# The last weight chunk of a two-block model on one core: sixteen transfers of eight partitions each in place of one of 128 partitions

### What is the reference?

```python
def expert_choice_ffn(h, router, w_gate, w_up, w_down):
    B, S, D = h.shape
    cap = CAPACITY_FACTOR * S // N_EXPERTS              # 32 tokens
    aff = jax.nn.softmax(jnp.einsum('bsd,de->bse', h, router).astype(jnp.float32), axis=-1)
    vals, idx = lax.top_k(aff.transpose(0, 2, 1), cap)
    xg = jax.vmap(lambda hb, ib: hb[ib])(h, idx)
    hid = jax.nn.silu(jnp.einsum('becd,edf->becf', xg, w_gate)) * jnp.einsum('becd,edf->becf', xg, w_up)
    y = jnp.einsum('becf,efd->becd', hid, w_down) * vals[..., None].astype(h.dtype)
    return jax.vmap(lambda ib, yb: jnp.zeros((S, D), yb.dtype).at[ib.reshape(-1)].add(yb.reshape(-1, D)))(idx, y)

...
        x = x + expert_choice_ffn(rms_norm(x, norm_ffn[l]), router[l], exp_gate[l], exp_up[l], exp_down[l])
    return rms_norm(x, norm_final)
```

### What was edited?

The last chunk is brought by sixteen transfers of 8 partitions (64 KB) each, issued one after another by SyncE, all into the same slot and adding to the same semaphore; TensorE's wait for that chunk is raised by 16 x 15. All other chunks are as before.

```diff
+LAST_PARTS = 16
...
         if j == 0:
-            self.pe.wait_ge(self.s.filled[slot], 16 * fill)
+            self.pe.wait_ge(self.s.filled[slot], 16 * fill + 16 * (LAST_PARTS - 1) * (self.mine == NCHUNKS - 1))
...
-        e.dma_start(m.slots[slot], dram["weights"][c]).then_inc(s.filled[slot], 16)
+        if c < NCHUNKS - 1:
+            e.dma_start(m.slots[slot], dram["weights"][c]).then_inc(s.filled[slot], 16)
+            continue
+        for part in range(LAST_PARTS):
+            rows = slice(part * P // LAST_PARTS, (part + 1) * P // LAST_PARTS)
+            e.dma_start(m.slots[slot][rows, :], dram["weights"][c][rows, :]).then_inc(s.filled[slot], 16)
```

### What did one profiled run look like?

The page is one execution under the profiler, slowest core; times in us unless marked ns, Lnnn a source line. Parts: engine busy times, 40 slices in busy tenths (PEclk is TensorE's granted clock), DMA queues, the critical chain, the costliest instruction groups (busy, mean ns, idle before and its releaser), DMA issues.

```text
span 1558.0 us, 29183 instructions
## 1 busy us (share of the span) xinstructions
PE 1392.1 (89%) x12700; PEld 1092.6 (70%) x12700; DVE 803.8 (52%) x1745; ACT 290.8 (19%) x706; POOL 76.0 (5%) x97
## 2 busy tenths in 40 slices
PE   8999999999999999999999999999986676677665
PEld 6778999997789999988777788878642232233223
DVE  6896999896649987656655745342310000000001
ACT  2552100012322000112433533210100000000001
POOL 0240000000000000010111104000000000000000
PEclk9999999999999999999999999999997787877777
DMA  9984667759724744433101103239899999999997
GB/s 395 393 324 162 227 244 285 295 234 416 310 82 189 290 171 178 166 135 138 71 39 56 56 29 107 110 121 416 333 419 420 420 420 420 420 421 419 420 420 291
DMA packets 58079, 407.54 MB, mean 262 GB/s; under 512 B 6232, under 2 KB 8536, under 8 KB 9312
## 3 DMA queue, kind: packets, MB, share of 16 engines
q1 hardware_dynamic: 52976, 383.01, 61.4%
q10 hardware_dynamic: 4976, 22.66, 3.7%
HBM read 404.59 MB, written 1.06 MB: 260 GB/s over the span
## 4 chain that ended last, share of the span: by engine, by line
PE 58%; DMA 25%; DVE 11%; ACT 2%; issue 1%; SPq 1%; POOL 1%; POOLq 0%; DVEq 0%; ACTq 0%
PE bank L677 58%; DMA arena<-weights 14%; DMA weight_ring<-weights 9%; DVE arena L2118 3%; DMA residual_T<-weights 2%; ACT arena L1661 2%; DVE arena L2124 2%; DVE arena L2146 1%; DVE weight_ring L2146 1%; SPq L3058 1%; PE bank L684 1%; DVE arena L2298 1%; DVE normed_T L2124 1%; DVE arena L2121 1%; POOL arena L2962 1%
## 5 line engine op out<-in xcount | busy, mean ns | idle before, releaser
L677 PE MATMUL bank<-arena 64*64 64x64 f32 (+6 forms) x6534 | 534.1, 299 | 63.3 <-DMA arena<-weights 53.5
L677 PEld LDWEIGHTS bank<-arena 64*64 64x64 f32 (+4 forms) x6534 | 413.4, 153 | 167.6 <-DMA arena<-weights 67.3
L677 PE MATMUL bank<-normed_T,weight_ring 128*128 128x256 f32 (+1 forms) x1680 | 354.5, 351 | 1.2 <-DVE arena L2118 0.6
L677 PEld LDWEIGHTS bank<-normed_T,weight_ring 128*128 128x128 f32 x1680 | 280.9, 191 | 36.0 <-issue 3.5
L677 PE MATMUL bank<-arena,weight_ring 128*128 128x256 f32 (+2 forms) x1468 | 286.3, 336 | 3.1 <-DVE arena L2124 1.6
L1661 ACT ACTIVATE arena<-bank 128x256 f32<-128x256 f32 (+4 forms) x320 | 115.2, 367 | 877.7 <-PE bank L677 526.3
L677 PEld LDWEIGHTS bank<-arena,weight_ring 128*128 128x128 f32 x1468 | 240.0, 191 | 29.7 <-issue 4.9
L2124 DVE SCALAR_TENSOR_TENSOR ies_modulation_rows_rstd<-ies_modulation_rows_rstd,bank 128x256 f32<-128x256 f32 x32 | 13.5, 421 | 278.8 <-ACT ies_modulation_rows_rstd L1661 153.2
L677 PE MATMUL bank<-normed_T,arena 128*128 128x128 f32 (+2 forms) x626 | 116.4, 338 | 5.8 <-DMA normed_T<-weights 3.7
L2118 DVE TENSOR_TENSOR arena<-bank,arena 128x256 f32<-128x256 f32 (+2 forms) x225 | 89.2, 419 | 53.4 <-PE bank L677 40.3
L677 PEld LDWEIGHTS bank<-normed_T,arena 128*128 128x128 f32 (+1 forms) x626 | 91.8, 186 | 15.6 <-DMA normed_T<-weights 5.1
(11 more groups left out here) (165 smaller groups left out, 764.1 us busy)
## 6 DMA issues: line engine op xcount, KB each, us to landing
weight_ring<-weights SPq DMA_DIRECT2D x198, 1024.0 KB, 6.9
arena<-weights SPq DMA_DIRECT2D x151, 1024.0 KB, 26.8
arena<-weights ACTq DMA_DIRECT2D x14, 1024.0 KB, 19.9
normed_T<-weights SPq DMA_DIRECT2D x7, 1024.0 KB, 27.7
residual_T<-weights SPq DMA_DIRECT2D x7, 1024.0 KB, 27.9
arena<-packed ACTq DMA_DIRECT2D x1, 2785.5 KB
arena<-bias_by_distance ACTq DMA_DIRECT2D x2, 1024.0 KB, 10.8
arena<-x SPq DMA_DIRECT2D x1, 1024.0 KB, 5.0
```

The lines of the kernel that those rows point to most:

```text
L677: return e.matmul(out, lhsT, rhs, start=start, stop=stop, skip_group_check=True)
```

### How fast was the old version?

| | before |
|---|---|
| median of 3 runs, us | 1559.18 (1558.94 to 1560.15) |
| profiled execution: its own time, us | 1559.96 |
| its span, us | 1558.0 |
| PE busy | 1392.1 us (89%) |
| DMA, mean over the span | 262 GB/s |
| mean granted TensorE clock, share of full speed | 0.938 |

### What was predicted before the run?

The last chunk's landing, with about 6 us of tail behind it, was taken to set the end; landing slip and issue delay, together about 2.6 us over 1559.2, gave 1561.8 us, range 1559.1 to 1564.6.

### Faster or slower?

The edit hardly moved the run time (+0.33%).

| | before | changed |
|---|---|---|
| median of 7 runs each, us | 1558.92 (1557.98 to 1560.15) | 1563.96 (1562.4 to 1566.01) |
| ratio, 95% interval | 1 | 1.0033 (1.0023 to 1.0043) |
| profiled execution, its own time, us | 1559.96 | 1564.68 |
| its span, us | 1558.0 | 1562.6 |
| mean granted TensorE clock | 0.938 | 0.939 |

The account below looks back on a forecast made before the run.

Parts of the forecast that it names:

- double share: Last chunk's load: if the same eight engines serve all sixteen parts, each carries twice its share, 2.5 us more.
- the sum: The forecast's total added time from landing slip and issuing, taken as about 2.6 us.
- within 0.2%: Outcome for the whole kernel: time changes by no more than 0.2%; chance 0.54.
- slower: Outcome for the whole kernel: slower by over 0.2%; chance 0.44.
- An earlier landing is worth at most 0.3 us: Last chunk: TensorE finishes the 32 matmuls before it at 1547.29 us, the chunk lands at 1547.53, capping any gain.
- Eight rows fill at most eight engines: Each part of the last chunk: packets average 7.1 KB, about one 8 KB row, so eight rows are eight packets.
- the worse of the prediction's two cases: End of the load: the engine that ends last is one of the eight; landing slips 2.5 to 3.9 us, otherwise 0 to 1.5.
- Sixteen completions in place of one: On each of the eight engines serving the last chunk: extra completions, counted in the landing slip beside the 2.5 us.
- the bad case: Last chunk's landing slips by 2.5 to 3.9 us if the engine that ends last is among the eight.
- Issuing costs little: Sixteen issues take 7 us, or 34 us with a full queue; only the second delays the last parts, by 2 to 5 us.

### Why was the prediction right in time and incomplete in cause?

The main cause: the chunk landed 4.2 us later, at 1551.69 us in place of 1547.53, because the DMA engine that ends last carries two shares of it and also comes to them late. Cut into parts of eight partitions, each part goes through eight of the sixteen engines, and the engine that ends last serves all sixteen parts. It spent 5.0 us on sixteen rows at full rate (0.31 us each), 2.5 us more than on eight. It began them 1.7 us later by the clock of the span, 2.8 us later counted from the issue, because from 1538 to 1544 us every busy engine was slow: 15 GB/s each (209 GB/s at a share of 0.88 of sixteen) in place of 26.

The slow rows alone are enough to slow the kernel. Cut into eight blocks of sixteen partitions, with no double share, it took 1563.58 us beside 1559.4 (ratio 1.0026, 1.0016 to 1.0036); cut into eight by columns, with all 128 partitions in each transfer and each busy engine at 24 GB/s, it took 1559.28 beside 1558.72 (1.0002, 0.9992 to 1.0012). The number of transfers and of completions was the same in both. The slowness goes with a few neighbouring partitions of SBUF being written: it changed its pattern when the rows were spread there alone (25, then 13 GB/s for each busy engine) and not when they were spread in DRAM alone (20, 17, 14).

- The time. Predicted were 1561.8 us, within 1559.1 to 1564.6; 1563.96 was measured, a ratio of 1.0033 (1.0023 to 1.0043). The direction and the range held; the sum was too small, 2.6 us of 5.0. The likelier of the three outcomes had been put at "within 0.2%" with 0.54, and "slower" came, given 0.44.
- An earlier landing is worth at most 0.3 us. No run contradicts it: none was faster by the medians than the kernel before.
- Eight rows fill at most eight engines, and if always the same eight serve all parts, each carries twice its share, 2.5 us more. Both held as far as the traces show: there are 112 more short packets, which is 16 x 8 - 16, and the engine that ends last has sixteen rows with a completion behind each, in 5.0 us in place of 2.5. The engine that ends last was one of the eight, the worse of the prediction's two cases.
- What the prediction left out is where the engines write. It let every row, also those of the older chunks, move at the rate of the steady stream, where a row of 8 KB took 0.45 to 0.55 us from 1538 to 1544 us. This term stood at nothing and measured 1.7 to 2.8 us of the landing. It can carry a loss alone: with sixteen partitions and half the columns in each of sixteen transfers, every engine carried only 64 KB and the kernel still took 1563.27 us beside 1559.4 (1.0022, 1.0013 to 1.0032).
- Sixteen completions in place of one were given up to 1.4 us. They cost next to nothing: on the last engine at work, the rows with a completion behind each came every 313 ns, as in the stream before. Two transfers, of 119 and 9 rows, cost more than sixteen: 1567.21 us beside 1559.75.
- That the bad case, 2.5 to 3.9 us of slip, came near the 4.2 us measured is in part luck: the 1.4 us for completions stood where the slow rows should have.
- Writing every fourth partition in each part of eight took the early slow stretch away (26 GB/s for each busy engine) and left a later one at half rate; the time was 1564.27 us beside 1559.75. The double share stayed, and the matmuls behind the landing ran at half clock.
- Issuing costs little. It held: sixteen issues took from 1519.28 to about 1530 us, over 20 us ahead of the landing.
- Not in the sum at all is TensorE's clock behind the landing. In the traced execution before, the granted clock was 1.00 through the last matmuls. In that of the change it fell to 0.50 within them, 1.21 us in place of 0.82 for the last 16, 0.4 us. In the runs by blocks of sixteen partitions it was 0.50 for all of them, 1.98 us in place of 1.12 for the 32 and 1.33 in place of 0.82 for the 16, 1.4 us.

The Trainium skill ("SBUF — State Buffer", "Door 1: The DMA port swizzle") says that the bandwidth of a DMA depends on how many of the sixteen ports of SBUF its partitions reach; by it neighbouring partitions, which share ports, would be slow together. The runs agree with it where they can: the slowness went with the partitions written and not with the rows read, when only one of the two was spread. That it is the ports, and not another part of the path into SBUF, no run here shows by itself.

### What carries over to other kernels?

Cut a transfer by columns and keep all 128 partitions in each piece; by blocks of partitions, even the last megabyte of a stream of hundreds cost 4 to 5 us, and 7.5 us as 119 and 9 rows. Do not make the pieces too small: with 1 KB of each row eight pieces cost 0.6 us, within the noise, and with 512 bytes sixteen cost 2.4. Look also at how many engines a piece uses: pieces of 16 or 128 partitions used all sixteen here, pieces of 8 only eight, and the double share cost 2.5 us of the landing. When a stream thins out at the end, divide its rate by the busy share: engines that run dry and engines that are in each other's way look alike in the rate alone (311 and 209 GB/s here) and not in the rate for each busy engine (26 and 15). Before splitting a transfer, ask what its earlier landing could win; here it was 0.3 us.

### What did the runs show of the hardware that was not expected?

- Transfers slow down others that were issued before them: the rate thins 3 us earlier than before, and from 1538 to 1544 us fourteen engines were busy and all slow, where a part uses only eight. One chunk of 1 MB was enough.
- Spreading eight rows over every fourth partition gave packets of mostly two sorts, 309 ns and 610 to 640 ns, a factor of two.
- With many rows the queue seems to hold back by rows and not by bytes. Sixteen transfers of eight rows were issued in 11.20 us, and eight transfers of 128 rows, again 1 MB in all, took 19.90 us (the first and the second line below). With few rows the number of transfers counts: sixteen of sixteen rows took 11.21 us, eight of sixteen rows 7.31.

```profile
1519.28 11.20 SPq L3064 DMA_DIRECT2D weight_ring<-weights  x16
```

```profile
1519.12 19.90 SPq L3064 DMA_DIRECT2D weight_ring<-weights  x8
```
